# Delta rule: the projections of all heads in one three-pass stage, by DRAM to the heads

**Trace summary.** One profiled execution on the slowest core, in us unless ns is written; L12 is line 12 of the kernel. 1 busy time (PEld: TensorE's weight loads), 2 busy tenths in 40 slices (PEclk: granted clock), 3 DMA queues, 4 the chain that ended last, 5 costly groups with the idle time before them and its releaser, 6 DMA issues. The chain is left out here.

```text
span 4669.2 us, 53085 instructions
## 1 busy us (share of the span) xinstructions
PE 3883.7 (83%) x21979; PEld 3246.5 (70%) x21979; DVE 1552.2 (33%) x2556; ACT 1368.8 (29%) x2298; POOL 1284.7 (28%) x1170
## 2 busy tenths in 40 slices
PE   5689878878999778987868997479999879796998
PEld 4467677767997657776858996257677764675776
DVE  1333324543420143324542321333334321214541
ACT  3222332233221322333243221333333320323222
POOL 3111112144543311112144542012232120433543
PEclk9777788888999878798978998668898879897999
DMA  5011111152432301111152433100001002231222
GB/s 178 19 39 35 35 55 44 45 164 78 135 127 77 97 21 41 41 60 43 52 155 99 136 127 104 42 23 19 21 20 32 10 17 66 81 99 46 94 90 77
DMA packets 142055, 320.35 MB, mean 69 GB/s; under 512 B 48118, under 2 KB 59766, under 8 KB 141558
## 3 DMA queue, kind: packets, MB, share of 16 engines
q1 hardware_dynamic: 122160, 278.72, 19.1%
q10 hardware_dynamic: 19654, 38.23, 2.4%
HBM read 287.68 MB, written 33.52 MB: 69 GB/s over the span
## 5 line engine op out<-in xcount | busy, mean ns | idle before, releaser
L228 POOL TENSOR_TENSOR weights_lo<-weights,weights_hi 128x1024 fp32r<-128x1024 f32 (+1 forms) x422 | 904.5, 2144 | 2317.0 <-ACT weights_hi L225 2317.0
L219 PE MATMUL psum<-uT_hi,weights_hi 128*128 128x264 f32 (+1 forms) x2816 | 871.4, 309 | 47.8 <-issue 20.4
L219 PE MATMUL psum<-uT_hi,weights_lo 128*128 128x264 f32 (+1 forms) x2816 | 852.0, 303 | 0.0
L219 PE MATMUL psum<-uT_lo,weights_hi 128*128 128x264 f32 (+1 forms) x2816 | 850.3, 302 | 0.0
L225 ACT ACTIVATE weights_hi<-weights 128x1024 fp32r<-128x1024 f32 (+1 forms) x422 | 404.5, 959 | 1106.3 <-PE psum L219 759.4
L219 PEld LDWEIGHTS psum<-uT_hi,weights_hi 128*128 128x128 f32 x2816 | 592.0, 210 | 84.4 <-issue 53.3
L219 PEld LDWEIGHTS psum<-uT_hi,weights_lo 128*128 128x128 f32 x2816 | 590.8, 210 | 0.0
L219 PEld LDWEIGHTS psum<-uT_lo,weights_hi 128*128 128x128 f32 x2816 | 589.2, 209 | 0.0
L219 PE MATMUL psum<-hT,weights 128*128 128x512 f32 (+1 forms) x736 | 267.3, 522 | 6.9 <-DVE hT L228 5.8
L219 PE MATMUL psum<-weights_hi,middle_hi 128*128 128x512 f32 (+1 forms) x572 | 225.6, 394 | 9.7 <-POOL middle_lo L228 9.7
L219 PEld LDWEIGHTS psum<-hT,weights 128*128 128x128 f32 x736 | 140.6, 194 | 124.5 <-issue 116.9
(11 more groups left out here) (422 smaller groups left out, 6859.2 us busy)
## 6 DMA issues: line engine op xcount, KB each, us to landing
weights<-in_stream SPq DMA_DIRECT2D x443, 512.0 KB, 3.6
scratch_gate<-yT SPq DMA_DIRECT2D x32, 264.0 KB, 2.2
gate<-scratch_gate SPq DMA_DIRECT2D x32, 264.0 KB, 3.5
scratch_h<-h ACTq DMA_DIRECT2D x16, 512.0 KB, 5.7
weights<-in_stream SPq DMA_DIRECT2D x64, 128.0 KB, 2.9
scratch_gate<-yT SPq DMA_DIRECT2D x32, 256.0 KB, 2.1
gate<-scratch_gate SPq DMA_DIRECT2D x32, 256.0 KB, 3.4
h<-scratch_h ACTq DMA_DIRECT2D x12, 512.0 KB, 4.9
```

The source lines that it names most:

```text
L219: return self.engine.matmul(*a, **k) if self.engine else SILENT
L228: return self.engine.tensor_tensor(*a, **k) if self.engine else SILENT
```

**Timings so far.**

| What | Value |
| --- | --- |
| time, median of 3 runs | 4669.47 us |
| profiled execution: its time, its span | 4670.68 us, 4669.2 us |
| granted TensorE clock, mean over the span | 0.864 |
| TensorE matmuls busy | 3883.7 us (83%) |
| VectorE / ScalarE / GpSimd busy | 1552.2 / 1368.8 / 1284.7 us (33% / 29% / 28%) |
| stage of the change | about 2886 to 3850 us of the span |

**Computes.**

```python
x = first_block(...)                                   # ends in rms_norm(h, ln_final)
hc = modulate(rms_norm_2(ctx, norm_pre_mix[l]), csh1, csc1)
hx = modulate(rms_norm_2(x, norm_pre_mix[l]), sh1, sc1)

p = h @ w_in                                           # h: 768 x 1024
qkv = silu(dwconv1d(p[..., OFF_Q:OFF_Z], conv_qkv))    # 3 taps
q, k, v = [a.reshape(b, t, 8, 128) for a in jnp.split(qkv, 3, axis=-1)]
q, k = l2norm(q) * 128 ** -0.5, l2norm(k)
beta = sigmoid(p[..., OFF_B:OFF_A])
g = -exp(a_log) * softplus(p[..., OFF_A:OFF_G] + dt_bias)
o_f, s_f = chunk_gated_delta(q, k, v, g[:, :, 0], beta[:, :, 0], init_states[0])
o_b, s_b = chunk_gated_delta(flip(q), flip(k), flip(v), flip(g[:, :, 1]), flip(beta[:, :, 1]), init_states[1])

# chunk_gated_delta, per chunk: a triangular solve, then a recurrence over the chunks
sol = triangular_solve(l_mat, rhs, lower=True, unit_diagonal=True)
v_new = u_i - w_i @ s
o = q_h @ s + qk_i @ v_new
s = s * exp(gl) + k_t.T @ v_new
```

**Change tried.** The residual stays in its tile `k.h`; the final norm writes to a new tile `x`, and the squares of x and of the context share one pair of table functions. The modulation rows and the clearing of the output move behind or to GpSimd. `hT` is split into `hT2` (high, low), the heads' weights are split too, and all 24 projections (8 heads, q, k and v) run in one stage in front, in three passes; each goes through one of four staging tiles to `scratch_raw` in DRAM, and `raw_sync` loads one head's three tiles at a time. The rates of both directions are computed at once, dealt out between the projections, as is the early preparation of head 0. Preparation is cut in two: early units (convolution to tokens) of head h+2 and late units (opening, Gram products, elimination) of head h+1. The tails of `solve` move from GpSimd to ScalarE.

```diff
-WHOLE = {"ada", "ab", "head", "fourier_in", "z"}
+WHOLE = {"ada", "ab", "fourier_in", "z"}
...
 def modulations_scalar(k, s):
...
-    store_residual(k, "mid", DEPTH - 1)
-    ac.wait_ge(*k.at("h_stored", "mid"))
...
 def inputs_scalar(k, s):
...
-    for i, first, rows in tiles_of(DEPTH - 1):
-        ac.dma_start(h[0:rows, i, :], t["scratch_h"][first:first + rows, :]).then_inc(*k.up("h_loaded", step=16))
...
+        source = k.h[:, 1 + i, :] if i < NC_X else s["ctx"][:, i - NC_X, :]
+        ac.activation(junk[:, :], source, ACT.Square, accum_out=squares[:, i:i + 1]).then_inc(*k.up("squared"))
...
+    norm_scalar(k, s["norm_ctx"])
+    norm_scalar(k, s["norm_mix"])
...
+    for kt in range(KD):
+        ac.activation(s["hT2"][0][:, kt, :], s["hT"][:, kt, :], ACT.Copy).then_inc(*k.up("hT_hi", kt))
...
+def first_units():
+
+    yield [("rate", 0, 0), ("rate", 0, 1)]
+    yield from ([("rate", 0, step)] for step in (2, 3, 4))
+    yield from early_units(0)
+
+
+def early_units(h):
 
     if h < DN:
-        yield [("clear", h, 0), ("clear", h, 1)]
         yield from ([("conv", h, x)] for x in range(3))
         for x in range(2):
             yield [("square", h, x)]
             yield [("unit", h, x)]
         yield from ([("tokens", h, x)] for x in (1, 2))
-        for d in range(2):
-            yield [("open", h, d)]
-            yield [("gram", h, d)]
+
+
+def late_units(h):
+
+    if h < DN:
+        yield [("clear", h, 0), ("clear", h, 1), ("open", h, 0)]
+        yield [("gram", h, 0)]
+        yield [("open", h, 1)]
+        yield [("gram", h, 1)]
         yield [("eliminate", h, 0)]
-    if h + 1 < DN:
-        for x in range(3):
-            yield [("project", h + 1, x)]
-            yield from ([] for _ in range(2))
+
+
+def prepare_units(h):
+
+    late = list(late_units(h + 1))
+    yield from late
+    yield from ([] for _ in range(SOLVED - len(late)))
+    yield from early_units(h + 2)
+
+
+SOLVED = 3 * (len(LEVELS) - FIRST_LEVEL) + 2
...
 def delta_turns():
-    for x in range(3):
-        yield ("project", 0, x)
-    yield from (x for unit in prepare_units(0) for x in unit)
+    yield from (x for unit in alternate(([("project", h, x)] for h, x in PROJECTS), first_units()) for x in unit)
+    yield from (x for unit in alternate(late_units(0), early_units(1)) for x in unit)
     for h in range(DN):
-        streams = [direction_units(h, d) for d in range(2)] + [prepare_units(h + 1)]
+        streams = [direction_units(h, d) for d in range(2)] + [prepare_units(h)]
         yield from (x for unit in alternate(*streams) for x in unit)
...
 def project_tensor(k, s, h, x):
-    i = k.index[("head", h), x]
-    features_tensor(k, i, lambda kt, a, b: (s["hT"][:, kt, a:b],), project_spans(x))
+    i = project_piece(k, h, x)
+    k.pe.wait_ge(*k.at("hT_lo", KD - 1))
+    features_tensor(k, i, lambda kt, a, b: columns_of(s["hT2"], kt, a, b), project_spans(x))
...
+    k.ac.dma_start(k.t["scratch_raw"][h, x][:, a0:T2], s["staged"][:, n % STAGED, 0:T2 - a0]).then_inc(
+        *k.up(f"raw_stored_{n % STAGED}", n, step=16))
...
+def raw_sync(k, s, h):
...
+        sp.wait_ge(*k.at(f"raw_stored_{n % STAGED}", n))
+        sp.dma_start(s["raw"][x](a0, T2), k.t["scratch_raw"][h, x][:, a0:T2]).then_inc(*k.up("raw_in", step=16))
...
 def solve_scalar(k, s, h, d):
...
+        ins = ac.activation(b["tail"][:, x], head["ktok"][:, x], ACT.Copy, scale=s["column"][:, d, TAIL, n, h:h + 1])
...
 def delta_pool(k, s):
...
+        k.po.tensor_tensor(s["hT2"][1][:, kt, :], s["hT"][:, kt, :], s["hT2"][0][:, kt, :].bitcast(F32),
+                           ALU.subtract).then_inc(*k.up("hT_lo", kt))
```

More of the change, by code:

```diff
@@ L60, with first_token, tiles_of, halves_of_layer @@
 HALVES = [(0, HALF), (HALF, L)]
+def first_token(l):
+    return META if l == DEPTH - 1 else 0
+def tiles_of(l):
+    return TILES[1:] if first_token(l) else TILES
+def halves_of_layer(l):
+    a = first_token(l)
+    middle = (a + L) // 2
+    return [(a, middle), (middle, L)]
+TWO = [(0, 512), (512, T2)]
+BQ, BK, AV, BV, CV, TOKW = 0, 256, 384, 512, 640, 768
+DI, DG = 0, 256
+SHIFT1, SCALE1, GATE1, SHIFT2, SCALE2, GATE2 = range(6)
+ADAS, ADA_PARTS, UPS = 12, 4, D_FF // MIX
+BETA, TAIL, MINUS_BE, GC = range(4)
+INCLUSIVE = 2 * len(LEVELS) + 1
+GATES, GATES_EARLY = 4 * KD, 20
+FILL_BANKS = (6, 7)
+GATES_IN = 4
+BLOCK = 16
+BLOCKS = P // BLOCK
+FIRST_LEVEL = LEVELS.index(BLOCK)
 def first_token(l):
@@ L457, in weights_sync @@
             gate_store_sync(k, *k.pieces[i - RAW_SLOTS][0][1:])
-        if (key, part) in INVERSE_BEFORE:
-            inverse_sync(k, k.second, INVERSE_BEFORE[(key, part)])
+        if (key, part) == (("head", RAW_SLOTS), 0):
+            raw_sync(k, k.second, 0)
+        if (key, part) == (("fourier_in",), RAW_SLOTS):
+            for h in range(DN):
+                if h + 1 < DN:
+                    raw_sync(k, k.second, h + 1)
+                inverse_sync(k, k.second, h)
         if i >= RAW_SLOTS:
@@ L2290, in second_layout @@
     mix = sp.top
-    s["h"] = sp.take("h", [P, NT, D])
-    s["x"] = s["h"][:, 1:NT, :]
-    inner = sp.top
+    sp.top = max(sp.top, k.h_at + 4 * NT * D)
+    s["x"] = sp.take("x", [P, NC_X, D])
     s["gain_final"] = sp.take("gain_final", [P, D])
-    s["final"] = {"tag": "final", "tiles": XT, "source": lambda i: s["x"][:, i, :],
-                  "squares": sp.take("final_squares", [P, 8]), "junk": sp.take("final_junk", [P, D])}
-    sp.top = inner
+    s["final"] = {"squares": sp.take("final_squares", [P, 8]), "junk": sp.take("final_junk", [P, D])}
     s["ctx"] = sp.take("ctx", [P, NC_CTX, D])
@@ L2360, in modulations_scalar, with columns_vector @@
         ac.activation(s["gated"][n][:, 0:512], k.view(key, P, 0, 512), ACT.Copy).then_inc(*k.read(key))
-    k.leave("modulations", "scalar")
 def modulations_vector(k, s):
+    ve, c = k.ve, k.c
+    key = ("gate_rows",)
+    ve.wait_ge(*k.full(key))
+    ve.tensor_copy(c["gate_rows"], k.view(key, 2 * KD, 0, P)).then_inc(*k.read(key))
+    for n in range(2):
+        key = ("gated", n, 1)
+        ve.wait_ge(*k.full(key))
+        ve.tensor_copy(s["gated"][n][:, 512:1024], k.view(key, P, 0, 512)).then_inc(*k.read(key))
+def columns_vector(k):
     ve, c = k.ve, k.c
@@ L2382, in modulations_vector @@
[L2382 to L2391, removed]
         ac.wait_ge(*mark)
-    for i, first, rows in tiles_of(DEPTH - 1):
-        ac.dma_start(h[0:rows, i, :], t["scratch_h"][first:first + rows, :]).then_inc(*k.up("h_loaded", step=16))
-    k.up_key("h_loaded", "mid")
+    for i in range(NC_CTX):
+        ac.dma_start(s["ctx"][:, i, :], t["ctx"][i * P:(i + 1) * P, :]).then_inc(*k.up(f"ctx_in_{i}", i, step=16))
@@ L2396, in inputs_scalar @@
     ac.dma_start(s["gain_final"][:, :], t["k_final"].to_broadcast([P, D])).then_inc(*k.up("gain_final_in", 0, step=16))
[L2397 to L2402, removed]
+    squares, junk, count = s["final"]["squares"], s["final"]["junk"], NC_X + NC_CTX
@@ new lines, in inputs_scalar @@
+    for i in range(count):
+        if i >= NC_X:
+            ac.wait_ge(*k.at(f"ctx_in_{i - NC_X}", i - NC_X))
+        ac.wait_ge(*k.now("squared"))
+        source = k.h[:, 1 + i, :] if i < NC_X else s["ctx"][:, i - NC_X, :]
+        ac.activation(junk[:, :], source, ACT.Square, accum_out=squares[:, i:i + 1]).then_inc(*k.up("squared"))
+    ac.wait_ge(*k.now("squared"))
+    ac.activation(squares[:, 0:count], squares[:, 0:count], ACT.Ln, scale=1.0 / D, bias=k.eps).then_inc(*k.up("squared"))
@@ L2403, in inputs_scalar @@
+    ac.wait_ge(*k.now("squared"))
+    ac.activation(squares[:, 0:count], squares[:, 0:count], ACT.Exp, scale=-0.5).then_inc(*k.up("rms_rate", "final"))
+    k.up_key("rms_rate", "ctx")
     norm_scalar(k, s["norm_ctx"])
     norm_scalar(k, s["norm_mix"])
-    for i, (first, rows) in enumerate(TOK):
-        if i:
-            ac.dma_start(t["scratch_h"][first:first + rows, :], h[0:rows, i, :]).then_inc(*k.up("h_stored", step=16))
+    for i in range(NC_X):
+        ac.dma_start(t["scratch_h"][META + i * P:META + (i + 1) * P, :], s["x"][:, i, :]).then_inc(*k.up("h_stored", step=16))
@@ L2413, in inputs_vector @@
     ve, x = k.ve, s["x"]
-    for mark in k.ends("modulations"):
+    columns_vector(k)
+    for mark in k.ends(("ffn", DEPTH - 1)):
         ve.wait_ge(*mark)
-    ve.wait_ge(*k.at("h_loaded", "mid"))
-    rms_vector(k, s["final"])
     ve.wait_ge(*k.at("gain_final_in", 0))
@@ L2435, in inputs_tensor, with inputs_pool @@
     k.leave("inputs", "tensor")
+def inputs_pool(k, s):
+    for mark in k.ends(("ffn", DEPTH - 1)):
+        k.po.wait_ge(*mark)
+    k.po.memset(s["o"][:, :, :], 0.0).then_inc(*k.up("o_cleared", 0))
 def delta_layout(k, sp, s):
@@ L2463, in delta_layout @@
     s["heads"] = []
-    for _ in range(2):
+    for n in range(2):
         head = {name: sp.take(f"head_{name}", [P, T2]) for name in ("ktok", "vtok")}
@@ L2467, in delta_layout @@
         s["heads"].append(head)
+        if n == 0:
+            top = sp.top
```

(167 more changed lines are left out.)

90 lines of the change are left out of this document (39 added, 51 removed).

**After the run.** Change in run time: -0.63%.

The changed kernel takes 4643.8 us, the median of 7 runs (4625.68 to 4656.73); the kernel before takes 4675.84 us on the same chip (7 runs). The ratio is 0.9937, with a 95% interval of 0.9921 to 0.9954: 0.6% faster. The forecast was 135 us, the gain is 32 us, and 4643.8 us lies above the range of 4475 to 4610 us.

What follows compares the result with a forecast made beforehand. Bound by a chain of transfers and small steps before the projections, then by TensorE in the head loop. Head 0's inverse 59 us later, 194 us back in the loop: net -135 us, 4535 us, range 4475 to 4610.

Steps and rivals of the forecast that it cites:

- the side: Whole kernel: faster, net -135 us; chances faster 0.93, within 0.2% 0.02, slower 0.05.
- Keeping the residual in place: Before the projections: saves 20 us, joint normalisation about 12 more, so the stage begins 32 us earlier.
- A head's projections in three passes: In front of the loop: 32 x 3 matmuls of 0.230 us, 22.1 us a head, 177 us for eight.
- the subtraction in the head loop: Head loop: 95.7 - 32.4 = 63 us left a head, taken as 68; 7 x 27.7 = 194 us back.
- gaps and convolutions: Head loop: two directions leave gaps, convolutions fall among recurrence steps, so 68 us a head is taken, not 63.
- the limit: Head loop: TensorE, busy 91.75 of 100 us, sets the period of 95.7 us a head.
- The front: Up to head 0's inverse: it leaves near 3172 instead of 3112.98, 59 us later; from activations, 91 us longer.
- taken to be hidden: Projections in front: rates and head 0's early preparation hide behind their 177 us.
- from the activations to the first three-pass matmul: In front: splitting the activations adds about 16 us before that matmul (estimate).
- from the last projection to head 0's inverse: After the projections: head 0 still needs opening, Gram products and elimination, about 50 us (estimate).
- The way named as the strongest to end slower: Head loop: fixed-order engine waits bind it, period near 95 us, the 59 us remain, about 4730 us; slower 0.05.

**Why the prediction was right about the side and wrong about the size.**

The measured gain is 32 us (4675.84 to 4643.8 us, ratio 0.9937, interval 0.9921 to 0.9954); 135 us had been forecast. The direction was right, and so were two terms. Keeping the residual in place was to bring the start of the projections forward by 32 us, and the normalised activations were ready 29.7 us sooner. A head's projections in three passes were to cost 22.1 us, and in an undisturbed stretch two heads took 44.24 us.

**The step that failed** is the subtraction in the head loop: a head took 95.7 us, 32.4 us of it projections, so what is left was to be 63 us, or 68 with some gaps. The loop after takes 80.8 us a head. Counted in passes (from VectorE's copy of one head's flip to the next head's), it was 96.5 us and is 84.8 us in the six passes that prepare another head. The term itself was misread: 64 of the matmul instructions counted, 27.7 us, belong to a stage behind the loop, and a head's projections held TensorE for 28.5 us. With that, 67 us are left, and the forecast's 68 holds next to nothing for gaps. But even the 28.5 us did not come back: a pass got 11.7 us shorter. TensorE's idle time in it grew from 8.6 to 18.1 us, and its other matmuls took 66.7 us instead of 59.2, at a mean granted clock of 0.76 instead of 0.88. Between the two profiled executions, 28 us apart where 135 had been forecast, the loop is 90 us worse than forecast, the way from the activations to head 0's inverse 24 us, the rest in front 4 us, and the last head is 11 us better.

The main cause of the small gain is a wait that the new order itself makes: dealing the same instructions out in another order gave back 55 us, more than half of what the forecast missed. The early preparation of head h+2 (convolution, unit length, tokens) now stands between the recurrence steps of head h. Its unit length is a chain of squares (ScalarE), sum (TensorE), Ln, Exp (ScalarE) and scaling (VectorE), and each engine meets the consumer straight behind the producer in its own list. So VectorE sits 9.2 us in front of q's scaling and 9.5 us in front of k's, 18.7 us a head, with a 0.34 us state update behind each; in the kernel before, where the unit length stood among the levels of the inverse, VectorE did not wait there in any of the six passes. TensorE idles 18 of 43 us in a recurrence, and its granted clock, a mean over the two levels 1.2 and 2.4 GHz, is 0.68 there against 0.91 in the levels and the solve, where it is busy 36.88 of 37 us. Three runs bear on it:

- With the same instructions and only the consumers dealt out one unit later, the time fell by 55 us more, to 4588.33 us (0.9825 of the kernel before), and a pass from 84.8 to 75.3 us. This much is order and nothing else; about half of it came as less idle time of TensorE (13.6 instead of 18.1 us a pass) and half as shorter matmuls, with the clock at 0.82.
- With the unit length left out for six heads, the time was 4547.19 us (one run) and a pass 67.8 us. The forecast had allowed about 5 us a head for gaps and convolutions; the unit length alone costs a pass 17 us. That 67.8 lies next to the forecast's 68 is chance, since the forecast's kernel still had the unit length in it.
- With one head's old f32 projection matmuls put back into each recurrence, the time was 4740.53 us (one run), and a pass grew by 15.5 us, though they had held TensorE for 28.5 us a head. So, in the new order, about half of what these matmuls hold lengthens a pass; against the rest stand 5.5 us less idle time and 9 us by which TensorE's other matmuls got shorter, at a clock of 0.90 instead of 0.76.

The Trainium skill, in "PSUM — Partial Sum Buffer", section "Engine vs sequencer instructions", says that the queues of ScalarE, VectorE and GpSimdE are strictly first in, first out. The trace agrees: the state update starts 0.61 us after the q scaling that it does not depend on, and that scaling had waited 9.20 us, though the matmuls that the update reads had ended 3.7 us before it started.

The profile before held the warning. Its last pass has no projections left and took 90.9 us, against 96.5 us for the six passes with them: 5.6 us for 28.5. It ended in a wait of 21.68 us on VectorE, for an inverse that was late: with the projections gone, the chain that prepares the next head set the pass. The new order took away that wait (the same copy now waits 0.46 us, and the last pass, with late but no early preparation in it, takes 59.2 us) and brought in those of the unit length. So the 5.6 us are a warning and not a forecast; the loop got 11.7 us a pass shorter. The prediction read TensorE as 91.75 of 100 us busy and took it for the limit; the busy share does not tell a matmul that fills a gap from one that makes others wait.

The front was the second, smaller miss, 24 us: the way from the ready activations to head 0's inverse became 114.9 us longer, where 91 had been forecast. The 24 projections took 198 us and not 177, because the rates and head 0's early preparation, taken to be hidden, are dealt between the first half of them. In that half TensorE was busy 89.14 of 98 us at a clock of 0.93, and part of what it did was the sums and transposes of head 0; in the second half it was busy 44 of 44 at 1.00. The rest was near its estimates: 17 us from the activations to the first three-pass matmul for 16, and 54 us from the last projection to head 0's inverse for 50. This is read from the trace; no run took the front apart.

The way named as the strongest to end slower was near the truth in its mechanism: it had the loop bound by waits between VectorE, ScalarE and TensorE in their fixed order, and the period near 95 us. The mechanism holds; the period was 80.8 us. That it did not stay near 95 fits the late preparation having moved off the path (the 21.68 us wait became 0.46), but no run took that part out.

What is left open: how much of the loop's 13 us a head is the lower clock by itself. Both runs that shortened the waits also raised the clock (0.76 to 0.82), so the two were not parted. Of the 32 us, the residual kept in place alone gave 15 us (0.9968, interval 0.9953 to 0.9983) in the kernel before, where its moved modulation rows stand on the path for some 8 us; the other 17 are left to the projections in front and the new order together by subtraction, and were not measured by themselves.

**What to carry to other kernels.**

Before the busy time of one engine is subtracted from a loop, look for an iteration of the same trace that lacks that work: the difference between two iterations already holds the gaps that the sum hides, as far as the order of the rest stays. And see that the window of the sum ends where the loop ends; here 27.7 of 227.0 us came from the stage behind it. When several streams are dealt to engines with fixed orders, keep a unit of another stream between a producer on one engine and its consumer on the next; here one unit of distance, with not an instruction changed, was worth 55 us, more than the change itself.

**What the runs showed of the hardware.**

Work added to TensorE's gaps cost less busy time than it holds: the matmuls put back into the recurrence, 28.5 us a head in the kernel before, raised TensorE's busy time by 20.8 us a pass, while the mean granted clock of the six passes went from 0.76 to 0.90.

In the unit length each Ln followed by an Exp brought two table loads of 1.28 us (before Ln at 3443.36 and before Exp at 3445.36 us in the changed kernel), four a head, 5.1 us of ScalarE. The Trainium skill, in "ScalarE: Activation LUTs", section "Table sets: the hidden batching unit", lists a table set that holds both functions and counts one load for the pair; the trace differs, and the measurement decides.

The tensor-tensor addition of the decay (40 x 768, f32) took 3.04 us once, on VectorE at 2972.90 us, where the same operation took 0.95 us at other times; GpSimd was splitting weights beside it from 2972.65 to 2975.13 us. Whether the one caused the other was not tried.
